# A longer TensorE warm-up, and the first weight tile loaded in three parts, in a hybrid decoder layer on eight cores

## Chip, cores and metric

One Trainium2 chip, eight cores. All eight run the same program on different data and do not exchange anything. The metric is the device time in microseconds of the slowest core.

## What is computed

One step of a one-layer decoder trunk in float32, for 1024 prompt tokens and eight sequences of 8 new tokens, width 1024:

```python
proj = u @ w_in                        # 1024 x 2576
q, k, v, g_gla, z_lr, x_rg, g_rg = jnp.split(proj, IN_SPLITS, axis=-1)
log_a = log_sigmoid(z_lr @ gla_w_gate + gla_b_gate) / GATE_TAU
o, s_new = gla_chunked(q, k, v, log_a, s_gla)         # gated linear attention
y_gla = rms_norm(o) * gla_norm_g * silu(g_gla)
xc, buf_new = causal_conv(x_rg, conv_buf, rg_conv_w, rg_conv_b)
hs, h_new = rg_lru(xc, h_rg, ...)                     # gated linear recurrence
y = concat([y_gla, hs * gelu(g_rg)]) @ w_out
x = layer_norm(DN_ALPHA * x + y, ...)
x = layer_norm(DN_ALPHA * x + swiglu(x, w_gate, w_up, w_down), ...)
```

`z_lr` has only 16 columns (`GATE_RANK`); it is the low-rank input of the decay gate.

## The kernel before

Each core owns 128 prompt tokens and 8 new ones (`W` = 136) and computes the recurrent parts over everything before its own tokens too, so that it needs nothing from other cores (`T` = 1032 tokens). The opening stage projects all 1032 tokens onto the low-rank z and onto six weight tiles of 128 columns (`UNITS`). x lies transposed in three chunks of 344 tokens (`NCH`, `CN`), each of eight blocks of 128 rows (`KC`).

The opening's products are split for accuracy: ScalarE copies a float32 operand to float32r (the high part: `xh`, `hi`, the copies of `zw`), VectorE or POOL subtracts (the low part: `xl`, `lo`), and PE sums three float32r products, high by high, low by high and high by low (`products`, L489 to L491). For z, high and low weights stand side by side in `zw`, so two products do (`low_rank_products`, L483 and L484).

`first_units(k)` does the low-rank unit and the first weight tile's unit of chunk k together: for each of the eight blocks c two low-rank and three key products, as x arrives. After three such calls, one per chunk, the remaining units follow. Later come the recurrence's gates (L538 to L540), the states (L570 to L572, float32r with 256 columns), the start state (L634), the own tokens' projections (L645), attention for the own tokens, the output projection (L761), the dense layer (L769, L812, float32 with 136 columns) and two layer norms. The float32 products show two records each, the float32r ones one.

What orders the start:

- SP issues every transfer, in program order: z's weights (`z_raw`, 64 KB), the first two blocks of weight tile 0 (`HEAD`, 128 KB), x parts 0 and 1 (172 KB each), the other six blocks (`REST`, 384 KB), x parts 2 to 7, `par`, then chunks 1 and 2 in four parts of 344 KB each, then tiles.
- ScalarE's queue, written by hand: z's two copies (L855), the head's copy (L858), x parts 0 and 1 (L830), the rest's copy (L862), the other x parts, then the reading of finished units.
- VectorE's queue: the head's difference (L1084), x parts 0 and 1 (L1080), the rest's difference (L1089), the other x parts.
- POOL: `ones_dv` (L405), zeros of `zw` (L408), z's differences (L413, `z_low`), masks and constants, some behind `par`.
- PE waits for `ones_made`, issues `N_WARM` = 11 float32 products of 128 columns on `ones_dv` (L466), whose results nothing reads, and goes on to `first_units(0)`, which waits for `z_low`, `head_low` and, block by block, `x_low`; from block 2 on for `tile_low`.

Of the kernel before, what the change touches and what calls it, by code (L numbers as in the profile page):

```python
# [23 lines left out]
F32 = mybir.dt.float32  # L24
F32R = mybir.dt.float32r
ACT = mybir.ActivationFunctionType
ALU = mybir.AluOpType
# [80 lines left out]
N_WARM = 11  # L108

# [24 lines left out]
def build(nc, xt, xn, xo, zw_in, wt, stream, par_in, gw_in, wgate_in, mask_in, state_in,  # L134
          y_out, st_out_d, sp_out, ss_out):
    with ExitStack() as ctx:
# [80 lines left out]
        soft = at("soft", [P, 2, T], R_SOFT)  # L217
        kd = at("kd", [P, 2, PRE], R_SOFT)
# [44 lines left out]
        def pa(a, n):  # L263
# [7 lines left out]
        z_loaded, head_loaded, par_loaded, gw_loaded, mask_loaded = (  # L271
            sem(n) for n in ("z_loaded", "head_loaded", "par_loaded", "gw_loaded", "mask_loaded"))
        wgate_loaded, xo_loaded, state_loaded = sem("wgate_loaded"), sem("xo_loaded"), sem("state_loaded")
        x_loaded = [sem(f"x_loaded{i}") for i in range(sum(X_CUTS))]
# [39 lines left out]
        HEAD, REST = slice(0, 2), slice(2, KC)  # L314
# [16 lines left out]
        def _(sp):  # L331
# [33 lines left out]
            sp.dma_start(z_raw[:, :, :], zw_in).then_inc(z_loaded, 16)  # L365

            sp.dma_start(raw[0][:, HEAD, :], wt[0][:, HEAD, :]).then_inc(head_loaded, 16)
            x_part(0)
            x_part(1)
            sp.dma_start(raw[0][:, REST, :], wt[0][:, REST, :]).then_inc(tile_loaded[0], 16)  # L370
            for i in range(2, X_CUTS[0]):
                x_part(i)
# [30 lines left out]
        def _(pool):  # L403
            step = Steps(pool, pool_step)
            pool.memset(ones_dv[:, :], 1.0 / DV).then_inc(ones_made, 1)  # L405

# [55 lines left out]
        def _(pe):  # L462

            pe.wait_ge(ones_made, 1)
            for i in range(N_WARM):
                pe.matmul(ps[7][:, 0:P], ones_dv[:, :], ones_dv[:, :], start=True, stop=True)  # L466
# [26 lines left out]
            def first_units(k):  # L493
# [3 lines left out]
                if k == 0:  # L497
                    pe.wait_ge(z_low, 1)
                    pe.wait_ge(head_low, 1)
# [3 lines left out]
                for c in range(KC):  # L503
                    if (k, c) == (0, REST.start):
                        pe.wait_ge(tile_low, 1)
                    if (k, c) in X_FIRST:
                        pe.wait_ge(x_low, X_FIRST.index((k, c)) + 1)
                    z_last, key_last = low_rank_products(u, c), products(u + 1, c)
# [315 lines left out]
        def _(act):  # L824
# [27 lines left out]

            act.wait_ge(z_loaded, 16)
# [3 lines left out]
            act.wait_ge(head_loaded, 16)  # L857
            act.activation(hi[0][:, HEAD, :], raw[0][:, HEAD, :], ACT.Copy).then_inc(head_high, 1)  # L858
            x_highs(0)
            x_highs(1)  # L860
            act.wait_ge(tile_loaded[0], 16)
# [645 lines left out]
```

## Time and profile before

| | us |
|---|---|
| median of the two runs shown | 327.11 (314.78 and 339.45) |
| the profiled execution | 314.7 |
| its span, slowest core (core 5) | 312.9 |
| spans of the eight cores | 309.2 to 312.9 |
| PE busy in the span | 299.4 (96%) |

The span goes from a core's first instruction to its last; the rest of the execution's time lies outside it. PE is TensorE's matmuls and PEld its weight loads, DVE VectorE, ACT ScalarE, POOL GpSimd, SP the engine that issues transfers. A row of the timeline has the start in us, the duration in us, the engine, the line of the kernel, the operation and its operands; in brackets stand the idle time before it and what ended it. A row of a group ends with its busy time in us, the mean of one in ns, and the idle time before it. PEclk is the granted share of TensorE's full clock: 1.00 is 2.4 GHz and 0.50 is 1.2 GHz. Matmuls overlap, so that one's duration is longer than the time from its start to the next one's.

### The profile page before, as it was taken

Reading aid. Unit: us, or ns where it says so; the run is one execution under the profiler, and the core shown is the slowest. Engines: PE = TensorE matmul, PEld = TensorE weight load, DVE = VectorE, ACT = ScalarE, POOL = GpSimd, SP = SyncE. Lnnn points to the kernel's source line nnn. Section 1 sums busy time; section 2 is a strip of 40 time slices with the busy share of each in tenths; the row PEclk is TensorE's granted clock in tenths of the full one; section 3 lists DMA queues with packets and bytes.
Section 4 is the critical chain, followed back from the end, with each engine's and each line's share of the span. In section 5 each row is a group of like instructions: output and inputs, shape, how many; then the busy total and the mean of one; then the engine's idle time right before and its main releaser. Section 6 shows DMA issues by size and latency. Waiting matters only on the chain.

```text
span 312.9 us, 5472 instructions; the slowest of 8 cores (309.2 to 312.9 us)
## 1 busy us (share of the span) xinstructions
PE 299.4 (96%) x2344; PEld 295.8 (95%) x2344; DVE 148.9 (48%) x269; ACT 121.7 (39%) x217; POOL 18.6 (6%) x43
## 2 busy tenths in 40 slices
PE   6899999999999999999999999999999999999980
PEld 6799999999999999999999999999999999999980
DVE  1566789798999986828512780000000010002025
ACT  3666686978597529212581350001000002000013
POOL 3103000000000000000001330000000000000202
PEclk9599999999999999999799999999999999999995
DMA  6998320201055987995358768889899998950002
GB/s 120 283 302 251 107 61 10 69 0 67 2 173 182 323 284 251 289 323 196 134 158 277 270 239 265 275 272 282 274 291 288 293 284 296 272 175 2 0 0 72
DMA packets 12680, 60.33 MB, mean 193 GB/s; under 512 B 1664, under 2 KB 3952, under 8 KB 7024
## 3 DMA queue, kind: packets, MB, share of 16 engines
q1 hardware_dynamic: 12656, 59.99, 60.4%
q8 instruction: 18, 0.29, 0.4%
q14 instruction: 6, 0.05, 0.1%
HBM read 59.15 MB, written 0.84 MB: 192 GB/s over the span
## 4 chain that ended last, share of the span: by engine, by line
PE 90%; DVE 4%; DMA 2%; ACT 1%; SPq 1%; issue 0%; ACTq 0%; DVEq 0%
PE ps L769 25%; PE ps L812 13%; PE ps L645 9%; PE ps L489 7%; PE ps L490 7%; PE ps L491 7%; PE ps L761 3%; PE ps L571 2%; PE ps L572 2%; PE ps L570 2%; DMA raw<-wt 2%; PE ps L483 1%; PE ps L484 1%; PE ps L539 1%; PE ps L538 1%; PE ps L540 1%
## 5 line engine op out<-in xcount | busy, mean ns | idle before, releaser
L769 PE MATMUL ps<-x,slot 128*128 128x136 f32 x672 | 78.1, 279 | 0.4 <-ACT x L1057 0.4
L769 PEld LDWEIGHTS ps<-x,slot 128*128 128x128 f32 x672 | 77.9, 190 | 0.6 <-ACT x L1057 0.6
L489 PE MATMUL ps<-xh,hi 128*128 128x344 f32 x144 | 46.8, 325 | 0.0
L490 PE MATMUL ps<-xl,hi 128*128 128x344 f32 x144 | 46.6, 324 | 0.0
L491 PE MATMUL ps<-xh,lo 128*128 128x344 f32 x144 | 46.5, 323 | 0.0
L812 PE MATMUL ps<-hid,slot 128*128 128x136 f32 x352 | 41.3, 279 | 0.0
L812 PEld LDWEIGHTS ps<-hid,slot 128*128 128x128 f32 x352 | 41.0, 190 | 0.0
L1411 DVE TENSOR_TENSOR hid<-sl,ps 128x136 f32<-128x136 f32 x21 | 6.2, 296 | 68.6 <-PE ps L769 68.2
L1069 ACT ACTIVATE sl<-ps 128x136 f32<-128x136 f32 x21 | 5.9, 283 | 67.4 <-PE ps L769 67.4
L645 PE MATMUL ps<-x_own,slot 128*128 128x136 f32 x224 | 28.9, 291 | 0.0
L645 PEld LDWEIGHTS ps<-x_own,slot 128*128 128x128 f32 x224 | 28.1, 200 | 0.6 <-issue 0.5
L491 PEld LDWEIGHTS ps<-xh,lo 128*128 128x128 f32 x144 | 27.6, 192 | 0.0
L489 PEld LDWEIGHTS ps<-xh,hi 128*128 128x128 f32 x144 | 27.6, 192 | 0.0
L490 PEld LDWEIGHTS ps<-xl,hi 128*128 128x128 f32 x144 | 27.6, 192 | 0.0
L1049 ACT ACTIVATE sqr<-cen 128x136 f32<-128x136 f32 (+1 forms) x12 | 4.0, 353 | 51.5 <-DVE cen L1354 51.4
L571 PE MATMUL ps<-kdt_l,hi 128*128 128x256 f32 x56 | 15.8, 282 | 0.0
L1131 DVE SCALAR_TENSOR_TENSOR xc<-xr,par,xc 128x1036 f32<-128x1036 f32 x12 | 15.6, 1298 | 0.4
L570 PE MATMUL ps<-kdt_h,hi 128*128 128x256 f32 x56 | 15.8, 281 | 0.0
L572 PE MATMUL ps<-kdt_h,lo 128*128 128x256 f32 x56 | 15.7, 280 | 0.0
L761 PE MATMUL ps<-y,slot 128*128 128x136 f32 x128 | 15.2, 279 | 0.0
L761 PEld LDWEIGHTS ps<-y,slot 128*128 128x128 f32 x128 | 15.0, 190 | 0.0
L1107 DVE TENSOR_TENSOR lo<-raw,hi 128x1024 fp32r<-128x1024 f32 x12 | 14.5, 1217 | 0.8 <-ACT hi L835 0.8
(237 smaller groups left out, 415.6 us busy)
## 6 DMA issues: line engine op xcount, KB each, us to landing
slot<-stream SPq DMA_DIRECT2D x44, 1024.0 KB, 6.3
raw<-xn SPq DMA_DIRECT2D x7, 512.0 KB, 3.5
x_raw<-xt SPq DMA_DIRECT2D x8, 344.0 KB, 9.1
raw<-wt SPq DMA_DIRECT2D x5, 512.0 KB, 5.5
x_raw<-xt SPq DMA_DIRECT2D x8, 172.0 KB, 7.0
x_own<-xo SPq DMA_DIRECT2D x1, 544.0 KB, 18.3
y_out<-res SPq DMA_DIRECT2D x4, 136.0 KB, 1.9
mask<-mask_in SPq DMA_DIRECT2D x1, 518.0 KB, 17.7
```

The source lines that it names most:

```text
L489: pe.matmul(out, hi[b][:, c, :], xh[k][:, c, :], start=(c == 0), stop=False)
L490: pe.matmul(out, hi[b][:, c, :], xl[k][:, c, :], start=False, stop=False)
L491: return pe.matmul(out, lo[b][:, c, :], xh[k][:, c, :], start=False, stop=(c == KC - 1))
L570: pe.matmul(out, hi[b][:, d, :], kdt_h[:, t, :], start=(t == 0 and q == 0), stop=False)
L571: pe.matmul(out, hi[b][:, d, :], kdt_l[:, t, :], start=False, stop=False)
L572: ins = pe.matmul(out, lo[b][:, d, :], kdt_h[:, t, :], start=False, stop=(t == NT - 1 and q == 1))
L645: ins = pe.matmul(ps[n % 3][:, 0:W], weight(n * KC + c), x_own[:, c, :], start=(c == 0), stop=(c == KC - 1))
L761: ins = pe.matmul(ps[WO_BANKS[d % 3]][:, 0:W], weight(B_WO + b), y[:, c, :], start=first, stop=last)
L769: return pe.matmul(ps[2 * m + f % 2][:, 0:W], weight(B_GU + (2 * f + m) * KC + c), x1[:, c, :], start=(c == 0), stop=(c == KC - 1))
L812: ins = pe.matmul(ps[4 + d % 2][:, 0:W], weight(B_DN + b), hid[:, f, :], start=(f == 0), stop=(f == NF - 1))
L1107: dve.tensor_tensor(lo[b][:, :, :], raw[b][:, :, :], hi[b][:, :, :].bitcast(F32), ALU.subtract).then_inc(tile_low, 1)
L1131: ins = dve.scalar_tensor_tensor(out=x[:, :], in0=xr[:, c, j:j + XW], scalar=cw[:, j, c:c + 1], in1=x[:, :], op0=ALU.mult, op1=ALU.add)
```

## The change

PE's warm-up goes on after the eleven products with eight float32r products of 136 columns on a new tile `warm`, then three pairs of float32 products of 136 columns on the lower and the upper 64 rows of a new tile `warm_x`, then three pairs of float32r products of 128 columns on the two halves of `warm`'s rows. POOL fills both tiles (two buffers of 136 columns each) behind `ones_dv`; they lie where `soft` is written later. Four more of the old warm-up products (`keep_warm`) stand ahead of blocks 1, 2 (two) and 3 of chunk 0.

Weight tile 0 comes in three parts, blocks 0 and 1, 2 to 4, and 5 to 7, with x parts 0 and 1 behind the first, 2 and 3 behind the second and 4 to 7 behind the third. z's weights are issued behind x part 1, and ScalarE converts them behind x part 1 as well. PE does the key products of blocks 0 and 1 first, waits for `z_low`, and then does the low-rank products of both.

```diff
+N_SPLIT, N_HALVES = 8, 3
+N_FILL = [0, 1, 2, 1, 0, 0, 0, 0]
...
+        warm = at("warm", [P, 2, W], R_SOFT, F32R)
+        warm_x = at("warm_x", [P, 2, W], R_SOFT + size([P, 2, W]))
...
-        HEAD, REST = slice(0, 2), slice(2, KC)
+        HEADS = [slice(0, 2), slice(2, 5), slice(5, KC)]
+        HEAD_FIRST = [part.start for part in HEADS]
...
-            sp.dma_start(z_raw[:, :, :], zw_in).then_inc(z_loaded, 16)
-
-            sp.dma_start(raw[0][:, HEAD, :], wt[0][:, HEAD, :]).then_inc(head_loaded, 16)
+            def head(i):
+                sp.dma_start(raw[0][:, HEADS[i], :], wt[0][:, HEADS[i], :]).then_inc(
+                    head_loaded[i] if i < 2 else tile_loaded[0], 16)
+
+            head(0)
             x_part(0)
             x_part(1)
-            sp.dma_start(raw[0][:, REST, :], wt[0][:, REST, :]).then_inc(tile_loaded[0], 16)
-            for i in range(2, X_CUTS[0]):
+            sp.dma_start(z_raw[:, :, :], zw_in).then_inc(z_loaded, 16)
+            head(1)
+            x_part(2)
+            x_part(3)
+            head(2)
+            for i in range(4, X_CUTS[0]):
                 x_part(i)
...
             pool.memset(ones_dv[:, :], 1.0 / DV).then_inc(ones_made, 1)
+            pool.memset(warm[:, :, :].bitcast(F32), 1.0 / DV)
+            pool.memset(warm_x[:, :, :], 1.0 / DV).then_inc(ones_made, 1)
...
-            for i in range(N_WARM):
-                pe.matmul(ps[7][:, 0:P], ones_dv[:, :], ones_dv[:, :], start=True, stop=True)
+
+            def keep_warm(n):
+
+                for i in range(n):
+                    pe.matmul(ps[7][:, 0:P], ones_dv[:, :], ones_dv[:, :], start=True, stop=True)
+
+            keep_warm(N_WARM)
+            pe.wait_ge(ones_made, 2)
+            for i in range(N_SPLIT):
+                pe.matmul(ps[7][:, 0:W], warm[:, i % 2, 0:P], warm[:, 1 - i % 2, :], start=True, stop=True)
+            for i in range(N_HALVES):
+                pe.matmul(ps[5][:, 0:W], warm_x[0:64, i % 2, 0:P], warm_x[0:64, 1 - i % 2, :], start=True, stop=True)
+                pe.matmul(ps[6][:, 0:W], warm_x[64:128, i % 2, 0:P], warm_x[64:128, 1 - i % 2, :], start=True, stop=True)
+            for i in range(N_HALVES):
+                pe.matmul(ps[5][:, 0:P], warm[0:64, i % 2, 0:P], warm[0:64, 1 - i % 2, 0:P], start=True, stop=True)
+                pe.matmul(ps[6][:, 0:P], warm[64:128, i % 2, 0:P], warm[64:128, 1 - i % 2, 0:P], start=True, stop=True)
...
                 u = 2 * k
-                if k == 0:
-                    pe.wait_ge(z_low, 1)
-                    pe.wait_ge(head_low, 1)
...
                 for c in range(KC):
-                    if (k, c) == (0, REST.start):
-                        pe.wait_ge(tile_low, 1)
+                    if k == 0:
+                        keep_warm(N_FILL[c])
+                        if c < HEAD_FIRST[2] and c in HEAD_FIRST:
+                            pe.wait_ge(head_low, HEAD_FIRST.index(c) + 1)
+                        elif c == HEAD_FIRST[2]:
+                            pe.wait_ge(tile_low, 1)
                     if (k, c) in X_FIRST:
                         pe.wait_ge(x_low, X_FIRST.index((k, c)) + 1)
-                    z_last, key_last = low_rank_products(u, c), products(u + 1, c)
+                    if k or c > 1:
+                        z_last = low_rank_products(u, c)
+                    key_last = products(u + 1, c)
+                    if (k, c) == (0, 1):
+                        pe.wait_ge(z_low, 1)
+                        low_rank_products(u, 0)
+                        low_rank_products(u, 1)
...
+            head_highs(0)
+            x_highs(0)
+            x_highs(1)
             act.wait_ge(z_loaded, 16)
             for a in (0, Z_LO):
                 ins = act.activation(zw[:, :, a:a + RANK], z_raw[:, :, :], ACT.Copy)
             ins.then_inc(z_high, 1)
...
-            for i in range(2, sum(X_CUTS[:2])):
+            head_highs(1)
+            x_highs(2)
+            x_highs(3)
+            head_highs(2)
+            for i in range(4, sum(X_CUTS[:2])):
                 x_highs(i)
```

`head_highs(i)` and, on VectorE, `head_lows(i)` do for part i what L858 and L862, L1084 and L1089 do now for head and rest; VectorE's order follows ScalarE's.

## Rows read from the trace of the kernel before

**Rows 1.** All cores: span and mean granted TensorE clock

```profile
core 0: 312.8 us, clock 0.978
core 1: 309.2 us, clock 0.990
core 2: 310.8 us, clock 0.983
...
core 5: 312.9 us, clock 0.972
```

**Rows 2.** Stretches of core 5 (us; busy us by engine, PEclk, DMA share, GB/s)

```profile
1.06:5.86 4.80, 4.79 (x22) 4.60 (x22) 0.57 (x1) 1.84 (x4) 1.38 (x6) 1.00 0.61 90
5.86:7.76 1.90, 0.00 (x0) 0.03 (x1) 0.52 (x1) 0.65 (x2) 1.10 (x5) 1.00 1.01 261
...
8.85:15.68 6.83, 5.71 (x20) 5.30 (x21) 4.13 (x8) 4.48 (x9) 1.04 (x7) 0.50 0.96 286
...
152.20:155.60 3.40, 3.40 (x18) 3.40 (x17) 1.97 (x5) 2.49 (x4) 0.00 (x0) 0.50 0.49 207
```

**Rows 3.** Timeline of core 5, 0 to 16 us: start, us, engine, operation

```profile
0.81 0.20 POOL L405 MEMSET ones_dv<- 128x128 f32 x1 [0.29 <-POOLq L1484]
...
4.17 0.51 ACT L855 ACTIVATE zw<-z_raw 128x128 fp32r<-128x128 f32 x2 [2.08 <-DMA z_raw<-zw_in]
...
4.86 1.05 POOL L413 TENSOR_TENSOR zw<-z_raw,zw 128x128 fp32r<-128x128 f32 x2 [3.42 <-ACT zw L855]
...
7.60 0.49 ACT L830 ACTIVATE xh<-x_raw 128x344 fp32r<-128x344 f32 x1 [0.54 <-DMA x_raw<-xt]
...
9.06 0.84 ACT L862 ACTIVATE hi<-raw 128x768 fp32r<-128x768 f32 x1 [0.97 <-DMA raw<-wt]
...
11.47 0.60 PE L483 MATMUL ps<-xh,zw 128*112 128x344 f32 x1 [1.12 <-DVE xl L1080]
...
12.93 1.45 DVE L1080 TENSOR_TENSOR xl<-x_raw,xh 128x344 fp32r<-128x344 f32 x3 [0.71 <-ACT xh L830]
...
15.28 0.88 DVE L1080 TENSOR_TENSOR xl<-x_raw,xh 128x688 fp32r<-128x688 f32 x1 [0.90 <-ACT xh L830]
```

**Rows 4.** Timeline of core 5, last column of chunk 0, first of chunk 1

```profile
17.36 0.32 PE L483 MATMUL ps<-xh,zw 128*112 128x344 f32 x1
...
18.16 0.32 PE L483 MATMUL ps<-xh,zw 128*112 128x344 f32 x1
```

**Rows 5.** Timeline of core 0: first part of chunk 1, and its first product

```profile
15.45 0.88 DVE L1080 TENSOR_TENSOR xl<-x_raw,xh 128x688 fp32r<-128x688 f32 x1 [0.90 <-ACT xh L830]
...
18.01 0.32 PE L483 MATMUL ps<-xh,zw 128*112 128x344 f32 x1
```

**Rows 6.** Chain of waits of core 1, 0 to 18 us: start, us, what

```profile
7.17 6.92 DMA x_raw<-xt
...
14.92 0.89 DVE xl L1080
...
15.85 0.41 PE ps L483
```

**Rows 7.** Timeline of core 2: the first product of chunk 1

```profile
15.84 0.41 PE L483 MATMUL ps<-xh,zw 128*112 128x344 f32 x1 [0.52 <-DVE xl L1080]
```

**Rows 8.** Stretches of core 1, columns as in Rows 2

```profile
5.86:8.85 2.99, 1.63 (x9) 1.10 (x8) 1.03 (x2) 1.23 (x3) 0.00 (x0) 1.00 0.90 239
...
150.00:156.00 6.00, 6.00 (x50) 5.84 (x49) 2.01 (x5) 5.03 (x8) 0.00 (x0) 1.00 0.53 169
```

**Rows 9.** The page's costliest groups: full-width float32 products

```profile
L769 PE MATMUL ps<-x,slot 128*128 128x136 f32 x672 | 78.1, 279 | 0.4 <-ACT x L1057 0.4
```

**Rows 10.** Groups of core 5 between 120 and 126 us

```profile
L634 PE MATMUL ps<-slot,mt 128*64 128x128 f32 x64 | 3.7, 274 | 0.0
```

**Rows 11.** Timeline of core 5: float32r products of 256 columns, all engines free

```profile
118.04 0.28 PE L570 MATMUL ps<-kdt_h,hi 128*128 128x256 f32 x1
118.16 0.28 PE L571 MATMUL ps<-kdt_l,hi 128*128 128x256 f32 x1
```

More of the change, by code:

```diff
@@ L268, in build @@
         ps = [ctx.enter_context(nc.psum_tensor(f"ps{b}", [P, 512], F32)) for b in range(8)]
-        z_loaded, head_loaded, par_loaded, gw_loaded, mask_loaded = (
-            sem(n) for n in ("z_loaded", "head_loaded", "par_loaded", "gw_loaded", "mask_loaded"))
+        z_loaded, par_loaded, gw_loaded, mask_loaded = (
+            sem(n) for n in ("z_loaded", "par_loaded", "gw_loaded", "mask_loaded"))
         wgate_loaded, xo_loaded, state_loaded = sem("wgate_loaded"), sem("xo_loaded"), sem("state_loaded")
+        head_loaded = [sem(f"head_loaded{i}") for i in range(2)]
         x_loaded = [sem(f"x_loaded{i}") for i in range(sum(X_CUTS))]
@@ L851, in read, with head_highs @@
                 ins.then_inc(proj_read, 1)
+            def head_highs(i):
+                act.wait_ge(head_loaded[i] if i < 2 else tile_loaded[0], 16)
+                act.activation(hi[0][:, HEADS[i], :], raw[0][:, HEADS[i], :], ACT.Copy).then_inc(
+                    head_high if i < 2 else tile_high, 1)
+            head_highs(0)
+            x_highs(0)
+            x_highs(1)
             act.wait_ge(z_loaded, 16)
@@ L856, in _ @@
             ins.then_inc(z_high, 1)
[L857 to L861, printed above, removed]
-            act.activation(hi[0][:, REST, :], raw[0][:, REST, :], ACT.Copy).then_inc(tile_high, 1)
-            for i in range(2, sum(X_CUTS[:2])):
+            head_highs(1)
[3 more added lines that the diff above has]
+            for i in range(4, sum(X_CUTS[:2])):
                 x_highs(i)
@@ L1081, in x_lows, with head_lows @@
                                   ).then_inc(x_low, 1)
-            dve.wait_ge(head_high, 1)
-            dve.tensor_tensor(lo[0][:, HEAD, :], raw[0][:, HEAD, :], hi[0][:, HEAD, :].bitcast(F32), ALU.subtract
-                              ).then_inc(head_low, 1)
+            def head_lows(i):
+                if i < 2:
+                    dve.wait_ge(head_high, i + 1)
+                else:
+                    dve.wait_ge(tile_high, 1)
+                dve.tensor_tensor(lo[0][:, HEADS[i], :], raw[0][:, HEADS[i], :], hi[0][:, HEADS[i], :].bitcast(F32),
+                                  ALU.subtract).then_inc(head_low if i < 2 else tile_low, 1)
+            head_lows(0)
             x_lows(0)
             x_lows(1)
-            dve.wait_ge(tile_high, 1)
-            dve.tensor_tensor(lo[0][:, REST, :], raw[0][:, REST, :], hi[0][:, REST, :].bitcast(F32), ALU.subtract
-                              ).then_inc(tile_low, 1)
+            head_lows(1)
+            x_lows(2)
+            x_lows(3)
+            head_lows(2)
             def split_z(k):
@@ L1096, in split_z @@
                                   z[lows, k * CN:(k + 1) * CN].bitcast(F32), ALU.subtract).then_inc(z_split, 1)
-            for i in range(2, sum(X_CUTS[:2])):
+            for i in range(4, sum(X_CUTS[:2])):
                 x_lows(i)
```

## The prediction

> **What bounds the kernel now.** I read the spans of all cores first, then the granted clock by stretches, then the timelines and chains of the first 18 us. The time is that of the slowest core, and the eight cores run the same program without talking to each other, so the question is what makes one core slower than another. Cores 0 and 5 need 312.8 and 312.9 us, core 2 310.8, core 1 309.2, and the order of their mean clocks is the same [rows 1]. Two stretches explain it. On core 5 the eleven warm-up products run from 1.06 to 5.86 us; then TensorE (PE) has nothing until 7.76; from 8.85 to 15.68 the granted clock is 0.50, the lower of the two levels (1.2 GHz), with PE busy 5.71 of 6.83 us; and from 152.20 to 155.60 it is 0.50 again with PE full [rows 2]. (The clock column says 1.00 in the first stretch, but 22 records in 4.79 us are 0.218 us each, twice what the level of 2.4 GHz gives later, so the warm-up itself ran at the lower one.) Core 1 had products for 1.63 of the 2.99 us after its warm-up and kept 1.00 there, and kept it at 150 to 156 us as well [rows 8].
>
> What does the first fall cost? At full clock one column step c of the opening (two low-rank and three key products) takes 0.80 us: 17.36 to 18.16 [rows 4]. Core 5 starts step 2 at 11.47 and the first step of chunk 1 at 18.16, which is 6.69 us for six steps that need 4.80 [rows 3, 4]. But chunk 1 has a second bound. On core 1, at full clock, the chain just ahead of chunk 1 is a transfer of x, then ScalarE's copy, then VectorE's difference ending at 15.81, and PE's product at 15.85 [rows 6]; PE stood ready before that. Core 2 starts at 15.84 for the same reason [rows 7]. On core 5 that difference ends at 15.28 + 0.88 = 16.16, on core 0 at 15.45 + 0.88 = 16.33, and both start chunk 1 later, at 18.16 and 18.01 [rows 3 to 5]. So the most that an earlier or faster opening returns is 18.16 - 16.21 = 1.95 us on core 5 and 18.01 - 16.38 = 1.63 on core 0 (0.05 from the difference to the product, as on core 1), and nothing on cores 1 and 2.
>
> What follows chunk 1's start is the same length everywhere but for the second fall: 309.2 - 15.85 = 293.35 us on core 1, 310.8 - 15.84 = 294.96 on core 2, 312.8 - 18.01 = 294.79 on core 0, 312.9 - 18.16 = 294.74 on core 5 [rows 1, 4 to 7]. The fall at 150 us is thus worth 1.4 to 1.6 us, and nothing in the change touches it.
>
> **The warm-up's extension.** It starts when the eleven products end, 5.86 us. Eight float32r products of 136 columns: not in the trace. Above, a float32 product of 136 columns is two records of 78.1/672 = 0.116, 0.23 us [rows 9]; below, a float32r product of 256 columns takes 0.12 [rows 11], scaled to 136 columns 0.064. I take 0.12, since weights of 128 columns are loaded for each in both and it is the only float32r row near: 0.96 us (0.51 to 1.86). Three pairs of float32 products on 64 rows: 0.70 us if a pair costs as much as one product, 1.39 if they go one by one. Rows on halves of the rows are missing; on halves of the output's columns 64 records take 3.72/64 = 0.058 each where a full one takes 0.109 at full clock (128/136 of 0.116, and half of the warm-up's 0.218), so halves ran two at a time [rows 2, 9, 10]. I take pairs, 0.70. Three pairs of float32r products of 128 columns: 3 x 0.12 = 0.36 (0.18 to 6 x 0.22 = 1.31). Sum 2.02 us, bounds 1.39 and 4.56, all at full clock; at half clock twice that.
>
> The Trainium skill, "TensorE: Matmul & The Clock Gate", part on packing small matmuls, says that products on different row groups run at the same time in one array. By it the twelve halves are six products, as I count them; counted one by one they would add 0.70 + 0.36 us and the first real product would come at 8.9 instead of 7.9. No row here has row halves; the column halves agree with it.
>
> So the first real product can start at S = 5.86 + 2.02 = 7.88 us (7.25 to 10.42), against 7.76 on core 5 now. The four fill products (one ahead of step 1, two ahead of step 2, one ahead of step 3) are 2 x 0.109 = 0.22 each, 0.87 together. From S to chunk 1 PE needs 8 x 0.80 + 0.87 = 7.27 us if it never waits, so all of this hides as long as S is at most 16.38 - 7.27 = 9.11 on core 0 and 8.94 on core 5. Beyond, each us costs a us.
>
> The two memsets that the extension waits for hold 272 elements each; 128 take 0.20 us on POOL [rows 3], so both are done 0.86 us after 1.0, long before 5.86. They push POOL's clearing of zw back as much; z isn't there before 4 us.
>
> **z behind x.** z's transfer moves from first to fourth in SP's queue, and its conversion behind the first two x parts on ScalarE. On core 5 the second x part is converted at 7.60 to 8.09; z's two copies then take 0.51, to 8.60; POOL starts 0.18 later as now and takes 1.05: z_low at 9.83 [rows 3]. The program holds the low-rank products of steps 0 and 1 back for it. PE, having S = 7.88, has done the key products of both steps and one fill by 7.88 + 6 x 0.16 + 0.22 = 9.06, and idles 0.8 us. Then four low-rank products (0.64) and two fills (0.44): step 2 may start at 10.91. POOL's memsets behind z_low move back some 3.9 us (from 5.91 to 9.83); the next of its instructions that anyone needs waits for par, which queues behind chunk 0 as before.
>
> **The first weight tile in three parts.** Bytes ahead of what step 2 needs: before, z 64 + head 128 + x 344 + rest 384 = 920 KB for the weights and 1092 for x part 2; after, 728 and 900. At the 286 GB/s of this stretch [rows 2] 192 KB are 0.7 us, so weights land at 8.4 instead of 9.06 [rows 3]. ScalarE is free of z at 8.60; three blocks cost between 0.42 (two) and 0.84 (six), say 0.53; then x part 2, 0.49, to 9.6; VectorE follows with 0.6 and 0.52, to 10.3, before PE's 10.91. From step 2: 10.91 + 6 x 0.80 + 0.22 = 15.93, below the 16.21 at which chunk 1's data are ready. The last of chunk 0's parts are ready at 12.93 + 1.45 = 14.38 [rows 3], and step 7 comes at 15.13. Bytes ahead of chunk 1 are the same as before, and the one more transfer costs SP some 0.45 us of issuing, while the transfer on core 1's chain was issued 6.92 us before it landed [rows 6]: hidden. If the 0.28 us of slack is not there, each further 0.1 us shows at the end.
>
> **The sum.** With PE busy but for 0.8 us from 1.06 on, I take the clock to stay at the higher level. Core 0: 16.38 + 294.79 = 311.2 us; core 5: 16.21 + 294.74 = 310.95; core 2 stays at 310.8. The slowest falls from 312.9 to 311.2. The profiled execution took 314.7 us with a span of 312.9, so 1.8 lie outside: 313.0 us. The median shown, 327.11, is the mean of 314.78 and 339.45; the first agrees with the profiled execution, and my forecast is for such executions. Two per cent, about what a measurement of this kernel can tell from no change, would be 6.3 us.
>
> **Rivals.**
> (a) The clock falls on some core in spite of the fills: PE still waits for z_low, and data land unevenly. For: core 0's mean clock is low as well and it starts chunk 1 1.63 us behind its data [rows 1, 5], so core 5's long gap is not needed for a loss. Against: core 1 kept the clock with 1.63 of 2.99 us filled [rows 8]. Then the slowest core still has both falls: 314.7 us.
> (b) The extension costs its upper bound at full clock: S = 10.42, chunk 1 at 17.69, 17.69 + 294.79 + 1.8 = 314.3 us. For: nothing with 136 columns of float32r has a row.
> (c) Slower: the same upper price, and the extension runs at half clock for half of its work, because the clock rises late (the whole warm-up of core 5 ran at the lower level [rows 2]). 1.5 x 4.56 = 6.84, S = 12.70, chunk 1 at 19.97 on every core: 316.6 us. It decides from S = 18.01 - 7.27 = 10.74 us on, so when the extension takes over 4.9 us.
> (d) More: no core meets the fall at 150 us. Chunk 1 at 16.38 and core 1's remainder give 16.38 + 293.35 + 1.8 = 311.5 us. Against: three of the four cores shown have the longer remainder.
>
> **How the numbers follow.** Forecast 0.52, (a) 0.18, (b) 0.12, (c) 0.10, (d) 0.08. The forecast's own range is 312.2 to 313.8: the slowest core's data for chunk 1 may be ready anywhere from core 2's 15.8 to a spread as wide above core 0's 16.38, some 0.6 either way, and the remainders differ by 0.2. The whole range goes from 311.2 (just below (d)) to 316.2, short of (c), which with tails leaves out under 2 in 10. A gain over 2% would need under 308.4 us, less than the remainder at full clock with chunk 1 at 14 us allows: 0.02, for an unread effect. A loss over 2% needs over 321.0, beyond even (c): 0.03. Within 2%: 0.95.
>
> **What would show it.** After: PE without a gap over 1 us between 1.06 us and chunk 1; granted clock 1.00 in every stretch from 6 to 150 us on all cores; extension about 2 us long; chunk 1 starting 0.05 us after VectorE's difference on all cores, at 15.0 to 16.4; cores 1 and 2 unchanged; the fall near 150 us still on most cores; slowest span near 311.2. The forecast is wrong if chunk 1 starts behind its data, or a clock of 0.50 stands between 8 and 16 us.

## The result, and the profile after

The change makes the kernel faster by a fraction of a per cent: the ratio to the kernel before is 0.9936, 95% interval 0.9920 to 0.9952. The executions that it compares took 312.5 to 313.5 us, those of before 314.7 to 315.4; forecast were 313.0 in a range of 311.2 to 316.2. More than half of the executions after, the profiled one too, were in a slower state in which some cores have a granted clock of 0.81 from some 153 us on and take 334 us and more: the median of all eleven, 336.58, is such a one and lies outside the range, which was made for executions like the profiled one before and has no term for this; no ratio counts them, and of plain, long, cuts and cuts_spread, which had only such ones, only the opening is read.

The cores of the profiled execution that kept clear of 0.81, span and mean granted clock:

```profile
core 2: 310.1 us, clock 0.984
core 3: 308.5 us, clock 0.995
core 4: 308.2 us, clock 0.990
core 5: 308.8 us, clock 0.991
```

Against [rows 1] nobody is at 312.8. Core 5 by stretches, columns as in [rows 2]:

```profile
5.86:8.85 2.99, 2.99 (x32) 2.84 (x31) 1.38 (x3) 1.93 (x6) 0.61 (x2) 1.00 1.08 270
8.85:12.26 3.41, 3.41 (x25) 3.28 (x24) 3.00 (x7) 2.39 (x6) 1.64 (x5) 1.00 0.94 260
12.26:15.68 3.42, 3.42 (x23) 3.19 (x21) 1.19 (x3) 1.46 (x3) 0.90 (x7) 1.00 0.92 278
15.68:150.00 134.32, 133.72 (x1003) 131.96 (x1002) 110.08 (x165) 85.03 (x135) 3.42 (x4) 1.00 0.54 168
150.00:156.00 6.00, 6.00 (x50) 5.72 (x47) 2.46 (x6) 4.61 (x7) 0.00 (x0) 1.00 0.51 178
```

PE is full in these stretches and the clock of 0.50 between 8.85 and 15.68 us is gone. No core of the eight has 0.50 in the opening; before, three had it: cores 0, 5 and 7. Of the four above only core 2 meets the fall near 150 us. The extension on core 4 (timeline: start, us, engine, line, operation):

```profile
1.06 4.55 PE L483 MATMUL ps<-ones_dv 128*128 128x128 f32 x22 [1.06 <-POOL ones_dv L417]
5.37 1.09 PE L488 MATMUL ps<-warm 128*128 128x136 f32 x8
6.39 0.38 PE L490 MATMUL ps<-warm_x 64*128 64x136 f32 x1
6.40 0.38 PE L491 MATMUL ps<-warm_x 64*128 64x136 f32 x1
...
7.11 0.31 PE L493 MATMUL ps<-warm 64*128 64x128 f32 x1
...
7.58 0.42 PE L517 MATMUL ps<-xh,hi 128*128 128x344 f32 x1
...
9.94 0.40 PE L511 MATMUL ps<-xh,zw 128*112 128x344 f32 x1
```

Eight float32r products take 6.39 - 5.37 = 1.02 us, the three pairs on row halves 7.11 - 6.39 = 0.72, the last three 0.47: 2.21 us where 2.02 were forecast. The halves of a pair start 0.01 us apart, and a pair of float32 products costs 0.24 us where one full product takes 0.23 [rows 9], so they run side by side. The first real product stands at 7.58, step 2 at 9.94. Chunk 1 on core 5, the chain of waits (start, us, what), as [rows 6] before:

```profile
7.52 7.06 DMA x_raw<-xt
14.57 0.02 issue
14.60 0.79 ACT xh L865
15.38 0.02 issue
15.41 0.89 DVE xl L1121
16.30 0.04 issue
16.34 0.41 PE ps L511
```

The product starts 0.04 behind VectorE's difference: chunk 1 is bound by its data. That is so on seven of the eight cores; all start it between 15.41 and 16.71 us. Up to here the profile looks as forecast. The end does not. In the kernel before VectorE's last instruction ends 3.7 to 4.8 us ahead of the end of the span (mean of eight cores 4.02), afterwards 3.0 to 3.2 (mean 3.07), and nothing in the diff is there.

### The profile page after: what moved, and what is told of

It reads as the page before. It is cut to its first block, busy times and chain, and to the rows that moved or that the text cites. A ratio compares the mean times of both kernels' runs of the same rounds, so it can differ in the third digit from the quotient of the medians.

```text
span 335.2 us, 5546 instructions; the slowest of 8 cores (308.2 to 335.2 us)
## 1 busy us (share of the span) xinstructions
PE 325.3 (97%) x2378; PEld 321.9 (96%) x2378; DVE 149.3 (45%) x270; ACT 122.2 (36%) x218; POOL 18.3 (5%) x45
## 4 chain that ended last, share of the span: by engine, by line
PE 93%; DMA 2%; SPq 2%; DVE 1%; ACT 1%; issue 0%; ACTq 0%; DVEq 0%
PE ps L804 28%; PE ps L847 14%; PE ps L680 8%; PE ps L517 6%; PE ps L518 6%; PE ps L519 6%; PE ps L796 5%; DMA x_raw<-xt 2%; PE ps L606 2%; PE ps L605 2%; PE ps L607 2%; PE ps L810 1%; PE ps L754 1%; PE ps L573 1%; PE ps L575 1%; PE ps L574 1%
## 5 line engine op out<-in xcount | busy, mean ns | idle before, releaser
L804 PE MATMUL ps<-x,slot 128*128 128x136 f32 x672 | 93.9, 313 | 0.0
L804 PEld LDWEIGHTS ps<-x,slot 128*128 128x128 f32 x672 | 93.8, 222 | 0.0
L847 PE MATMUL ps<-hid,slot 128*128 128x136 f32 x352 | 47.3, 304 | 0.0
L847 PEld LDWEIGHTS ps<-hid,slot 128*128 128x128 f32 x352 | 47.1, 214 | 0.0
L518 PE MATMUL ps<-xl,hi 128*128 128x344 f32 x144 | 45.9, 319 | 0.0
L680 PE MATMUL ps<-x_own,slot 128*128 128x136 f32 x224 | 28.0, 285 | 0.0
L680 PEld LDWEIGHTS ps<-x_own,slot 128*128 128x128 f32 x224 | 27.2, 195 | 0.6 <-issue 0.5
L796 PE MATMUL ps<-y,slot 128*128 128x136 f32 x128 | 18.2, 313 | 0.0
L796 PEld LDWEIGHTS ps<-y,slot 128*128 128x128 f32 x128 | 18.0, 222 | 0.0
L1180 DVE SCALAR_TENSOR_TENSOR xc<-xr,par,xc 128x1036 f32<-128x1036 f32 x12 | 15.6, 1298 | 0.4
L1156 DVE TENSOR_TENSOR lo<-raw,hi 128x1024 fp32r<-128x1024 f32 x12 | 14.5, 1218 | 1.5 <-ACT hi L870 1.5
## 6 DMA issues: line engine op xcount, KB each, us to landing
mask<-mask_in SPq DMA_DIRECT2D x1, 518.0 KB, 16.8
```

The lines of the kernel that those rows point to most:

```text
L518: pe.matmul(out, hi[b][:, c, :], xl[k][:, c, :], start=False, stop=False)
L680: ins = pe.matmul(ps[n % 3][:, 0:W], weight(n * KC + c), x_own[:, c, :], start=(c == 0), stop=(c == KC - 1))
L796: ins = pe.matmul(ps[WO_BANKS[d % 3]][:, 0:W], weight(B_WO + b), y[:, c, :], start=first, stop=last)
L804: return pe.matmul(ps[2 * m + f % 2][:, 0:W], weight(B_GU + (2 * f + m) * KC + c), x1[:, c, :], start=(c == 0), stop=(c == KC - 1))
L847: ins = pe.matmul(ps[4 + d % 2][:, 0:W], weight(B_DN + b), hid[:, f, :], start=(f == 0), stop=(f == NF - 1))
L1156: dve.tensor_tensor(lo[b][:, :, :], raw[b][:, :, :], hi[b][:, :, :].bitcast(F32), ALU.subtract).then_inc(tile_low, 1)
```

## The experiments

Each ratio is to the kernel before, run on the same chip in the same rounds. "Falls" counts the cores of the one profiled execution that have a clock of 0.50 in the opening. "Low cores" are the share of all cores without 0.81, over all executions of a kernel, whose mean clock is under 0.9805, as cores 0 and 5 in [rows 1]. As a rule that takes two falls, one in the opening and the one near 150 us, so it misses a core with the first alone (core 7 before: one fall, 0.986). "End" is the time from VectorE's last instruction to the end of the span, mean of eight cores.

| kernel | ratio [95%] | falls | low cores | step 2, us | chunk 1, us | end, us |
|---|---|---|---|---|---|---|
| before | 1 | 3 of 8 | 25 to 32% | 10.4 to 11.7 | 15.5 to 18.2 | 4.0 |
| the change | 0.9936 [0.9920, 0.9952] | 0 | 0% of 70 | 9.6 to 10.8 | 15.4 to 16.7 | 3.1 |
| warm_only | 0.9978 [0.9939, 1.0016] | 0 | 0% of 84 | 10.5 to 11.5 | 15.5 to 16.8 | 4.3 |
| order_only | 0.9958 [0.9942, 0.9975] | 0 | 2% of 88 | 8.7 to 9.8 | 14.7 to 16.4 | 3.1 |
| z_only | 1.0027 [0.9994, 1.0059] | 6 | 33% of 64 | 9.8 to 11.6 | 15.4 to 18.5 | 3.9 |
| head_only | 0.9951 [0.9933, 0.9969] | 2 | 5% of 42 | 8.6 to 10.4 | 15.6 to 16.7 | 3.1 |
| dve_pad | 0.9958 [0.9925, 0.9992] | 1 | 15% of 48 | 9.9 to 11.6 | 15.2 to 17.3 | 3.1 |
| warm_pad | 0.9951 [0.9924, 0.9978] | 0 | 0% of 84 | 10.3 to 11.3 | 15.3 to 16.4 | 3.1 |

### The parts of the change alone

**warm_only**: the kernel before with the extension and the fills, transfers and queues as before.

```diff
+N_SPLIT, N_HALVES = 8, 3
+N_FILL = [0, 1, 2, 1, 0, 0, 0, 0]
...
+            pe.wait_ge(ones_made, 2)
+            for i in range(N_SPLIT):
+                pe.matmul(ps[7][:, 0:W], warm[:, i % 2, 0:P], warm[:, 1 - i % 2, :], start=True, stop=True)
...
+                    if k == 0:
+                        keep_warm(N_FILL[c])
```

> The longer warm-up and the four fill products alone; the transfers and conversions stay in the old order. Theory (clock): granted clock 1.00 from 6 us to the stretch near 150 us on every core, and nearly all of the gain: the slowest core 1.5 to 2.0 us faster than the kernel before, ratio about 0.994 to 0.995. Step 2 still waits for the rest of the weight tile at about 11 us, so PE idles up to 1 us ahead of it. Rival (order): without the new order of transfers the gain is small, ratio 0.998 to 1.000. Rival (both needed): the gap ahead of step 2 lets the clock fall on some core, ratio 0.997 to 1.000.

**order_only**: the changed kernel without extension and fills. **no_fill**: the changed kernel without the fills.

```diff
-N_SPLIT, N_HALVES = 8, 3
-N_FILL = [0, 1, 2, 1, 0, 0, 0, 0]
+N_SPLIT, N_HALVES = 0, 0
+N_FILL = [0, 0, 0, 0, 0, 0, 0, 0]
```

> The new order of transfers and conversions alone; no extension of the warm-up, no fill products. Theory (clock): PE idles 1 to 2 us after the eleven products and again for z and for step 2, so a clock of 0.50 stands somewhere between 8 and 16 us on one core or more, and the slowest core gains little: ratio 0.998 to 1.001. Rival (order): ratio 0.994, the same as the full change, since step 2 starts 1 us earlier.

```diff
-N_FILL = [0, 1, 2, 1, 0, 0, 0, 0]
+N_FILL = [0, 0, 0, 0, 0, 0, 0, 0]
```

> The full change without the four fill products between the first real ones. Theory: PE has less to do between 8 and 11 us (0.87 us less), but gaps stay under 1 us in one piece, so the clock holds and the ratio is that of the full change, 0.993 to 0.995. Rival: the fill products are what holds it; then 0.50 appears between 8 and 16 us on some core and the ratio is 0.997 to 1.000.

In warm_only no core has the low clock, but step 2 comes when it came before. Its core 6, timeline:

```profile
11.38 0.38 PE L502 MATMUL ps<-xh,zw 128*112 128x344 f32 x1 [0.46 <-DVE xl L1101]
...
16.76 0.41 PE L502 MATMUL ps<-xh,zw 128*112 128x344 f32 x1 [0.20 <-DVE xl L1101]
```

The interval of its ratio holds 1. Yet its chunk 1 starts at 15.5 to 16.8 us, as the change's does, here on six of eight cores right behind step 7; what it lacks is the short end. order_only has no extension at all, no fall in its profile, 2% low cores and 0.9958. So the extension is enough to keep the clock; without it the new order mostly keeps it, but not always: of order_only, order_cuts and head_only (both below) 3 of 24 profiled cores fall, while of the 96 profiled cores with the extension, or plain's products in its place, none does. no_fill's two times are 312.96 and 312.60, and its low cores 0% of 48: the fills do nothing that shows.

**z_only** and **head_only** split the order. z_only has z's weights behind x part 1 and the key products first, with the weight tile in two parts; head_only has the tile in three parts and z where it was. Neither has extension or fills.

```diff
 z_only, against order_only
-        HEADS = [slice(0, 2), slice(2, 5), slice(5, KC)]
+        HEADS = [slice(0, 2), slice(2, KC)]
 head_only, against order_only
+            sp.dma_start(z_raw[:, :, :], zw_in).then_inc(z_loaded, 16)
             head(0)
             x_part(0)
             x_part(1)
-            sp.dma_start(z_raw[:, :, :], zw_in).then_inc(z_loaded, 16)
...
-                    if k or c > 1:
-                        z_last = low_rank_products(u, c)
+                    z_last = low_rank_products(u, c)
```

> Of the change only z: its weights are issued and converted behind x part 1, and the key products of blocks 0 and 1 come first; weight tile 0 in two parts as before, no extension, no fills. Theory A (the gain comes from the first real product standing right behind the eleven warm-up products, as z no longer stands ahead of it): first product at 5 to 6 us, no stretch of clock 0.50 between 8 and 16 us, chunk 1 at its data or at most 0.5 us behind, since the weights of step 2 land 0.7 us later than with three parts. Slowest undisturbed span 310.5 to 311.5, ratio 0.996 (0.994 with a short end, which one more SP instruction could bring). Theory B (the parts of the weight tile carry it): step 2 waits for its weights, at 10.5 to 11.5 us, the clock falls on some cores as before and chunk 1 starts at 16.5 to 18, ratio 0.999.

> Of the change only the weight tile in three parts with the x parts between; z first in SP's and ScalarE's queue and low-rank products in their old place, no extension, no fills. Theory A (z's place carries the gain): the first product stays at 6.9 to 8.1 us with PE idle 1 to 3 us behind the warm-up, the clock falls on one to three of eight cores, and the slowest span stays above 311.5, ratio 0.998 (0.7 us of it from a short end, as this kernel has one more transfer). Theory B (the parts carry it): step 2 starts at 9.5 to 10.5 us, PE has no second gap behind the first products, the clock stays at 1.00, chunk 1 starts at its data; ratio 0.995 or less.

My theory had been that z's place carries the gain, because the first real product then stands at 5 to 6 us. It fell. z_only has that first product at 5.1 to 5.8 us and is not faster. Its core 5, timeline and stretches:

```profile
5.78 0.63 PE L514 MATMUL ps<-xh,hi 128*128 128x344 f32 x1
...
8.63 0.32 PE L509 MATMUL ps<-xl,zw 128*112 128x344 f32 x1
10.60 0.60 PE L508 MATMUL ps<-xh,zw 128*112 128x344 f32 x1 [1.65 <-DVE xl L1115]
```

```profile
8.85:12.26 3.41, 1.76 (x7) 1.69 (x7) 2.57 (x5) 2.25 (x6) 0.23 (x4) 0.65 0.98 293
12.26:15.68 3.42, 3.42 (x14) 3.42 (x13) 1.90 (x4) 1.45 (x3) 0.92 (x7) 0.50 0.94 291
```

The idle time only moves from ahead of the first product to behind the second block, where PE waits 1.65 us for step 2, and the clock falls again. What it waits for is on the chain of the kernel before (core 5):

```profile
2.65 6.39 DMA raw<-wt
9.04 0.02 issue
9.06 0.85 ACT hi L862
9.91 0.02 issue
9.94 0.96 DVE lo L1089
10.90 0.43 DVE xl L1080
11.33 0.14 issue
11.47 0.60 PE ps L483
```

384 KB of weights land in one transfer, issued at 2.65 us and 6.39 us on its way; then six blocks are copied (0.85) and subtracted (0.96) before x part 2's difference may go. head_only cuts exactly this: three blocks take 0.5 and 0.6. Its step 2 comes at 8.6 to 10.4 although its first product stands at 6.4 to 7.5, about as before, and core 5 is full from 8.85 us on. Cores 1 and 6 still fall, from 7.4 us on, about when a wait of 2.1 and 2.3 us for the first product ends (core 5, then core 6):

```profile
5.86:8.85 2.99, 2.15 (x9) 1.92 (x8) 1.88 (x4) 2.00 (x5) 0.00 (x0) 1.00 0.95 229
8.85:12.26 3.41, 3.41 (x19) 3.41 (x18) 2.34 (x5) 2.32 (x5) 0.00 (x0) 1.00 0.93 259
```

```profile
5.86:8.85 2.99, 1.40 (x5) 1.44 (x6) 1.72 (x4) 2.13 (x5) 0.00 (x0) 0.76 0.94 240
```

This early fall does not delay chunk 1: PE stands idle ahead of it for 0.4 us on core 1 and 1.2 us on core 6, waiting for its data.

**plain** replaces the extension by nine more of the old warm-up products, **long** makes it 32 float32r products instead of eight.

```diff
 plain
-N_WARM = 11
-N_SPLIT, N_HALVES = 8, 3
+N_WARM = 20
+N_SPLIT, N_HALVES = 0, 0
 long
-N_SPLIT, N_HALVES = 8, 3
+N_SPLIT, N_HALVES = 32, 3
```

> The full change with nine more of the old float32 products on 128 columns (9 x 0.218 = 1.96 us at full clock) in place of the eight float32r products and the twelve products on halves of the rows. Theory: only that PE is busy matters, not the kind of product; the clock holds and the ratio is 0.993 to 0.995. Rival: the kinds matter (row halves side by side, float32r) and with plain ones the clock falls between 8 and 16 us on some core, ratio 0.997 to 1.000.

> The full change with 32 float32r products of 136 columns in the extension instead of 8: 24 x 0.13 = 3.1 us more on PE ahead of the first real product, which then starts at 10.7 to 11.3 us. By the sum of the prediction chunk 1 starts 7.27 us later, at 18.0 to 18.6, now behind PE and not behind its data, 2.2 us later than in the full change: ratio 1.000 to 1.002. If the warm-up were hidden however long it is, the ratio would stay at 0.994.

With plain the first product stands at 7.6 to 8.5, chunk 1 at 15.2 to 16.3, and the clock is 1.00 on all cores up to there: for the clock the kind of product makes no difference. Whether it does for the time isn't shown, nor is the rise of the ratio that was expected of long, as neither has a ratio. long moves the first product to 9.9 to 11.4 us and chunk 1 to 17.2 to 18.6. Core 0:

```profile
11.05 0.42 PE L517 MATMUL ps<-xh,hi 128*128 128x344 f32 x1
...
18.33 0.32 PE L511 MATMUL ps<-xh,zw 128*112 128x344 f32 x1
```

18.33 - 11.05 = 7.28 us, and 7.27 to 7.29 on all eight cores: the prediction's 7.27 for PE's own time from the first product to chunk 1. The 24 products more move the first product back by some 3 us.

### The end of the kernel

The view of the transfers shows what differs in the last microseconds: core 1 before (the core of [rows 6]), then core 3 after. Both are of 303 to 312 us in 40 slices, with the queue of instructions:

```profile
DMA  0000000000791298868810000000000000000000
GB/s 0 0 0 0 0 0 0 0 0 0 251 319 48 92 348 249 319 218 290 281 44 19 24 10 0 0 0 0 0 0 0 0 0 0 0 0 0 0 0 0
...
q14 instruction: 1, 0.01, 0.6%
```

```profile
DMA  0001000000196069696950000000000010000000
GB/s 0 0 0 36 0 0 0 0 0 0 58 338 213 10 222 339 208 348 213 348 179 0 0 0 0 0 0 0 0 0 0 0 36 0 0 0 0 0 0 0
...
q14 instruction: 2, 0.02, 0.6%
```

After, a small transfer of 36 GB/s stands by itself in the fourth slice, then come the four transfers of `y_out`, and they stop at once. Before, it is not there; the outputs begin in the same slice and trail off over four more (44, 19, 24, 10 GB/s). The one instruction transfer of the window, 8 KB in one packet, then falls among the outputs: it starts 2.5 to 3.6 us ahead of the end and takes 0.6 to 1.7 us, by the trace's record of it, and the core on which it takes longest (core 7, 1.7 us) has the longest end, 4.8 us. After, it starts 4.6 to 4.8 us ahead of the end. Three kernels ask whose fetch it is, each the kernel before with one wait made five, on a semaphore that has its value by then:

```diff
 sp_pad
-            sp.wait_ge(proj_done, len(UNITS))
+            for _ in range(5):
+                sp.wait_ge(proj_done, len(UNITS))
 act_pad
-            act.wait_ge(ms_done, 1)
+            for _ in range(5):
+                act.wait_ge(ms_done, 1)
 dve_pad
-            dve.wait_ge(s_done, 1)
+            for _ in range(5):
+                dve.wait_ge(s_done, 1)
```

> The kernel before with four more waits on SP ahead of the state transfers, on a semaphore that has its value by then; nothing else. Theory A (the 0.7 us that the changed kernel is shorter by, behind the last VectorE instruction, come from an 8 KB instruction fetch that no longer falls among the last output transfers, because SP's program is a few instructions longer ahead of them): the fetch moves from 2.5 to 3.6 us before the end to over 4 us before it, the span ends 3.0 us behind VectorE's last instruction on every core instead of 3.7 to 4.8, and the slowest core gains 0.6 to 0.8 us, ratio 0.9977. Theory B (the end is shorter because of what the changed kernel does at its start): the end stays 3.7 to 4.8 us, ratio 1.000. The opening is that of before in both.

> The kernel before with four more waits on ScalarE, in the middle of the kernel, on a semaphore that has its value already; nothing else. Theory A (the last 8 KB instruction fetch is ScalarE's): it moves from 2.3 to 3.6 us before the end to 4.5 us or more before it, out of the output transfers; the end behind VectorE's last instruction shrinks from 3.7 to 4.8 us to 3.0, ratio 0.9977. Theory B (it is another engine's): fetch and end stay, ratio 1.000.

> The same four extra waits on VectorE instead. Theory A (the fetch is VectorE's): the fetch leaves the output transfers, the end shrinks to 3.0 us, ratio 0.9977. Theory B: both stay, ratio 1.000. If it stays in both kernels, the length of the programs is not what moves it.

sp_pad: 1.0006 [0.9991, 1.0022], end as before. act_pad: 1.0023 [0.9993, 1.0053], end as before (3.6 to 4.2 us). dve_pad: 0.9958 [0.9925, 0.9992], its end 3.0 to 3.1 us on all eight cores. Core 1 in the same window, its transfer alone in the tenth slice:

```profile
DMA  0000000001000000781395969700000000000000
GB/s 0 0 0 0 0 0 0 0 0 36 0 0 0 0 0 10 285 285 39 126 358 198 348 218 334 256 19 0 0 0 0 0 0 0 0 0 0 0 0 0
```

So the fetch is VectorE's, and four waits that wait for nothing, in the middle of the kernel, shorten the end by 1.0 us (mean 4.02 to 3.07; from 3.7 on cores 0 and 5, the slowest before). Its ratio may hold some luck with the opening too: one core of its profile falls there, and three of the kernel before. The changed kernel gets the same short end from the third part of the weight tile, which adds one wait and one subtraction to VectorE; every kernel with that part has the short end, z_only and warm_only, without it, do not. The Trainium skill, "Vector Engine (DVE) Microarchitecture Reference", section on instruction fetch and dispatch, gives an instruction 64 bytes. By that figure the 8 KB of the packet are an estimated 128 instructions, so that one or two more in the program could move the point of a fetch; no run here counts them.

**warm_pad** is warm_only with dve_pad's waits; **change_again** is the change, once more beside others.

```diff
 against warm_only
-            dve.wait_ge(s_done, 1)
+            for _ in range(5):
+                dve.wait_ge(s_done, 1)
```

> The kernel before with the extension and the fills (as warm only, 0.9978) and the four extra VectorE waits of dve_pad. Theory A (the two effects are independent, and the extension alone leaves step 2 at 10.5 to 11.5 us and chunk 1 up to 16.8): the end is 3.0 us behind VectorE, ratio 0.9978 less 0.0025 to 0.004, so 0.994 to 0.9955: about the change's, or 0.3 us above it. Theory B (the clock alone decides the opening): ratio as the change's 0.9936 or lower.

> The changed kernel itself, beside the others on one chip. If the extension and the fills add to what the weight tile's parts give, its ratio is below 0.9951 by 0.001 or more, as the 0.9936 of the first measurement says; if they add nothing, it is 0.995 to 0.996 here. Chunk 1 at 15.4 to 16.7 us, end 3.0 us behind VectorE, spans to 310.6 in either case.

warm_pad's interval holds the change's 0.9936, with the transfers in their old order. change_again gave one time, 312.88, and no ratio, so its question, whether the extension adds to what the parts give, stays open; low cores 0% of 32, chunk 1 at 15.1 to 16.8 us, end 3.0 to 3.2.

### Chunk 1, and the fall near 150 us

If chunk 1 waits for its data, finer parts should bring them earlier. **cuts**: the changed kernel with eight parts of chunk 1's x; **order_cuts**, **cuts_no_fill** and **head_warm** are the same with other openings.

```diff
-X_CUTS = [8, 4, 4]
+X_CUTS = [8, 8, 4]
 order_cuts too
+N_SPLIT, N_HALVES = 0, 0
 order_cuts and cuts_no_fill too
+N_FILL = [0, 0, 0, 0, 0, 0, 0, 0]
 head_warm: head_only with
+N_SPLIT, N_HALVES = 8, 3
+X_CUTS = [8, 8, 4]
```

> The full change with chunk 1 in eight parts of 172 KB instead of four of 344. Theory (chunk 1's data are the bound): the first part lands 0.6 us earlier and its two conversions take 0.49 + 0.52 instead of 0.78 + 0.88, so chunk 1 starts up to 1.2 us earlier, then at PE's own end of chunk 0 (0.4 to 0.8 us earlier): ratio 0.991 to 0.993. Rival: the total of the data of chunk 1 bounds it, a later part is waited for instead, ratio 0.993 to 0.995.

> The changed kernel without extension and fills, and with chunk 1's x in eight parts of 172 KB instead of four of 344 KB. Where PE stands ready before chunk 1's first part (0.3 to 1 us on most cores with the new order), the part that PE waits for is half as large and should be ready 0.6 us earlier: ScalarE 0.49 and VectorE 0.52 instead of 0.9 and 0.88, and half the transfer. Theory A: chunk 1 starts at 14.3 to 15.8 us, slowest span 309.8 to 310.3 and ratio 0.9935, 0.5 us below the order alone. Theory B (four more transfers and eight more element-wise instructions cost queue time further on, or bring later x parts late): chunk 1 starts earlier but the remainder grows by as much, ratio 0.9955.

> The changed kernel without the four fills, and chunk 1's x in eight parts of 172 KB instead of four of 344 KB. Theory A (the extension keeps the clock, the finer parts bring chunk 1's data 0.6 us forward): no clock of 0.50 before 140 us, step 2 at 9.3 to 10.3, chunk 1 at 14.2 to 15.6 us on all cores, slowest span 309.7 to 310.2, ratio 0.992, some 0.5 us below the change. Theory B (PE stands at its own bound by then): chunk 1 starts where step 7 ends, ratio as the change's in this batch within 0.001.

> Of the change the weight tile in three parts and the extension, without fills, z in its old place, and chunk 1's x in eight parts. Theory A (with step 2's weights early and the clock kept, PE's own time from the first product on is the bound): first product at 7.5 to 8.6 us, step 2 at 9.1 to 10.3, chunk 1 at 14.2 to 15.6, ratio 0.992 to 0.9935. Theory B (z's two copies ahead of the others on ScalarE and its 64 KB ahead in SP's queue make the x parts late): step 2 at 9.8 to 11, chunk 1 at 15 to 16.5, ratio 0.995.

In cuts all eight cores start chunk 1 exactly 0.80 us behind step 7, at 14.9 to 16.0: the bound is PE now. In head_warm they stand at 14.5 to 15.0. The times hardly follow: order_cuts 0.9941 [0.9921, 0.9961] with low cores 0% of 44, cuts_no_fill 0.9940 [0.9904, 0.9977], head_warm one time of 312.3. None is told apart from the change. In order_cuts, which has no extension, core 6 falls from 13.4 us and starts chunk 1 only at 17.46, with a mean clock of 0.985 that isn't counted as low:

```profile
12.26:15.68 3.42, 3.01 (x12) 3.01 (x13) 2.80 (x6) 2.60 (x7) 0.91 (x7) 0.66 0.95 302
```

Two things are left. One is chunk 2: an earlier chunk 1 can meet it before its data are there. Core 6 of head_warm starts chunk 1 at 14.69 and then idles 2.33 us ahead of chunk 2; it needs 310.0 us without a fall near 150 us (chain of waits):

```profile
11.99 9.79 DMA x_raw<-xt
...
22.61 0.89 DVE xl L1118
...
23.64 0.39 PE ps L511
```

The other is the fall near 150 us, which some core still meets: in cuts_no_fill core 2 meets it and needs 310.6 - 15.76 = 294.8 us from chunk 1 on, core 4 does not and needs 307.0 - 14.35 = 292.6.

**spread** went for that fall: six of the eight products of the own tile 10 between the narrow ones of attention, so that these don't stand in a row. **cuts_spread** is that with cuts.

```diff
-            def attend(s):
+            def attend(s, between=lambda: None):
...
+                    between()
...
-            attend(1)
-            for n in range(10, 12):
-                own(n)
+            attend(1, own_between)
+            for c in blocks:
+                ins = own_product(10, c)
+            ins.then_inc(own_done, 1)
+            own(11)
```

> The full change, and in the stage near 148 us six of the eight products of the own projection number 10 stand between the narrow attention products of the new tokens instead of behind them. Same work. Theory: the fall near 150 us follows the 2.1 us of products of 8 to 16 columns; with wide ones between them it is gone on all cores, the remainder after chunk 1's start is 293.3 us everywhere, and the slowest core gains 1.4 to 1.6 us more than the full change: ratio 0.988 to 0.990. Rival: the fall has another cause (the whole stage from 139 us, or the power of what follows); then it stays, ratio 0.993 to 0.995. Rival: attention's result is 1.5 us later and that is waited for; then up to 1 us slower than the full change.

> Both additions to the full change together: chunk 1 in eight parts, and wide products between the narrow ones near 148 us. If both act and are independent, the gains add: 2.0 + 1.5 + 0.5 us on the slowest core, ratio 0.986 to 0.989. If neither does, 0.994.

spread is slower: 1.0032 [1.0018, 1.0046]. Core 3, 313.5 us, by stretches:

```profile
147.00:150.00 3.00, 3.00 (x23) 2.56 (x21) 1.03 (x2) 1.98 (x4) 0.00 (x0) 1.00 0.00 0
150.00:153.00 3.00, 3.00 (x21) 2.58 (x22) 0.86 (x2) 0.86 (x2) 0.00 (x0) 0.84 0.70 227
153.00:157.00 4.00, 4.00 (x22) 3.67 (x19) 2.06 (x5) 2.22 (x3) 0.00 (x0) 0.50 0.23 96
157.00:160.00 3.00, 3.00 (x16) 2.77 (x15) 0.00 (x0) 1.35 (x2) 0.00 (x0) 0.69 0.00 0
```

The clock is at 0.50 for (1.00 - 0.84)/0.5 x 3 + 4.00 + (1.00 - 0.69)/0.5 x 3 = 6.8 us, where core 2 after has 3.4. The fall is not prevented: three of the eight cores have it twice as long, two as before. The three without it (cores 0, 5 and 7) need 293.5 us from chunk 1 on, where the change needs 292.5 to 292.6, so the new order of products also costs some 1 us by itself. cuts_spread (chunk 1 at 14.5 to 15.9) says nothing on the fall.

## Why the prediction was right or wrong

The step that failed is the remainder: "What follows chunk 1's start is the same length everywhere but for the second fall", taken over unchanged from the kernel before. It came out 0.5 to 0.9 us shorter, at an end that no step looked at. Beside it, core 0's 16.38 was too early for the last chunk 1, and what the weight tile's three parts do for the clock was missed. The median of all eleven executions has no term in the sum at all. That the forecast of 313.0 lies close to 312.5 to 313.5 is in part luck.

**The clock in the opening: right.** No clock of 0.50 between 6 and 150 us on any core of the change, in the profile; 0% low cores over all executions, where before had 27%.

**What does it: incomplete.** The prediction said that the clock stays since PE is busy but for 0.8 us, and it was the extension and the fills that were to keep it so; it counted the parts of the weight tile as 0.7 us of earlier weights alone. The runs show two ways to the same end. The extension alone holds the clock, although one core still idles 1.75 us ahead of step 2, and chunk 1 starts at 15.5 to 16.8. The weight tile's parts alone bring step 2 to 8.6 to 10.4 and let two of eight cores fall, early, where chunk 1 still waits for its data (15.6 to 16.7). The fills do nothing that shows, and z's move alone helps nothing (six of eight cores fall): it needs the parts behind it. Whether extension and parts together give more than one of them is not shown: 0.9936 for the change, 0.9951 for warm_pad and for head_only, with overlapping intervals.

**The extension's price: right in its place, 9% small.** 2.21 us for 2.02: float32r products of 136 columns 0.128 (taken 0.12), the pairs of float32 halves 0.72 for 0.70, the float32r halves 0.47 for 0.36. It is hidden, as S, 7.3 to 8.5 us, stays under 8.94. Rivals (b) and (c), which had S at 10.42 and 12.70, needed prices that are not there. On the Trainium skill's rule of packing ("TensorE: Matmul & The Clock Gate", part on packing small matmuls), the trace agrees: row halves start 0.01 us apart, and a float32 pair costs 0.24 us as against 0.23 for one full product; a float32r pair of 128 columns costs 0.16, one float32r product of 136 columns 0.13.

**z behind x: right in kind, too late.** POOL has z on core 5 at 8.24 + 1.19 = 9.43 us, forecast 9.83, since the second x part was converted at 7.17 and not at 7.60. PE reaches the low-rank products at 9.48 and so never idles the 0.8 us that were forecast. Step 2 comes at 10.56 there, forecast 10.91.

**From S to chunk 1: right.** 7.27 forecast, 7.27 to 7.29 measured in long.

**Chunk 1 bound by its data: right on seven of eight cores.** On core 2 it starts right behind step 7, 15.00 + 0.80 us. And core 7 starts it at 16.71, and change_again's core 1 at 16.77, where the forecast took core 0's 16.38; 0.4 of the 0.6 us of spread that it allowed are used.

**The remainder: wrong.** Forecast was the same length as before, 293.35 us without the fall. After it is 308.5 - 16.02 = 292.5 on core 3; with the fall it is 310.1 - 15.80 = 294.3 on core 2, forecast 294.8. The term is 0.5 to 0.9 us too long, and the end is all of it: less the end, core 3 needs 292.5 - 3.0 = 289.5 after, and core 1 before 293.4 - 3.9 = 289.5.

**The sum: close by errors that cancel.** Forecast -1.7 us, all in the opening; measured -2.0. Of this the end is worth 1.0 us by the mean of eight cores (4.02 - 3.07) and 0.6 to 0.7 by cores 0 and 5, the slowest before, whose end was 3.7; by dve_pad's ratio it is 0.0042 x 314.5 = 1.3 (0.3 to 2.4). By the profiles that leaves 1.0 to 1.4 us for the opening, 0.3 to 0.7 less than forecast. warm_only x dve_pad, 0.9978 x 0.9958 = 0.9936, is the change's ratio, but the two together as measured, warm_pad, gave 0.9951; the intervals hold both, so that the effects add exactly isn't shown.

Rival (a), a fall on some core in spite of the fills, is out: none on the 16 cores of the change's two profiles. Rival (d), no core at the fall near 150 us, is out too: core 2 has it.

## What to carry to other kernels

Ask of an idle stretch what the product behind it waits for, and shorten that chain: in z_only an earlier start ahead of it only moved the gap, and the clock's fall with it. Then look for the next wait: in the change it was chunk 1's data, and with finer parts of these it was chunk 2's on some cores. Before a tile's weights are needed block by block, load them in parts as the products take them. Look at the last microseconds of a kernel as well: where an instruction fetch falls among the last outputs, a few instructions more on one engine decide over some 1 us, and every change of that engine's program may take or give it by chance, so a small ratio should be split into opening, middle and end before it is believed.

## What I had not expected of the hardware

- An 8 KB instruction transfer of VectorE collides with the outputs: among them it takes 0.6 to 1.7 us in the kernel before and the end is 0.7 to 1.8 us longer; ahead of them, in the changed kernel, it takes 0.3 to 0.6 us.
- Nine products of the old kind hold the clock as well as the extension of three kinds, on all eight profiled cores.
- Mixing 136-column products between narrow ones near 150 us made the stretch of 0.50 longer on three of eight cores, 6.8 us for 3.4. Why is open.
